# Attention's normalisation: the reciprocal of the sums as a power on GpSimd

### Which function is being tuned?

```python
s = jnp.einsum('bqhd,bkhd->bhqk', q[:, start:end], k[:, :end]).astype(jnp.float32) * scale
p = jax.nn.softmax(jnp.where(causal, s, -jnp.inf), axis=-1)
outs.append(jnp.einsum('bhqk,bkhd->bqhd', p.astype(v.dtype), v[:, :end]))
...
y_a = mla_attention(...) * jax.nn.silu(z_a)
y_b = spatial_gating(u, v, ...) * jax.nn.silu(z_b)
merged = (jax.nn.sigmoid(g_a) * jnp.einsum('bsc,cd->bsd', y_a, w_oa[l])
          + jax.nn.sigmoid(g_b) * jnp.einsum('bsc,cd->bsd', y_b, w_ob[l]))
x = layer_norm(DN_ALPHA * x + jnp.einsum('bsd,de->bse', merged, w_out[l]), ln_g[l], ln_b[l])
```

### What was edited?

ScalarE copies the sums instead of taking their logarithm, and no longer takes an exponential at the end of a pair. GpSimd raises the 128x512 tile of sums to the power -1, with a column of -1 broadcast along the row as the second operand (the column epsq is written anew for it), and then multiplies as before. The plan's model of the order of work gets other times for the two engines; it only sets the order of steps.

```diff
-                    act += 1510
-                    pool = max(pool, act + SIGNAL) + 6100
+                    pool = max(pool, act + SIGNAL) + 10000
...
+            w.wait_ge(a_r, 16)
+            e.memset(epsq[:], -1.0).then_inc(g_rd, 1)
+            w.wait_ge(g_rd, 1)
+
             def gated(u):
                 pp = u // 2
                 c, h, p, orow, drow = heads(u)
-                w.wait_ge(a_rd, pp + 1)
+                w.wait_ge(a_ln, u + 1)
+                e.tensor_tensor(out=L2[pp % 2], in0=L2[pp % 2], in1=epsq[:, 0:1].broadcast_to([128, 512]), op=ALU.pow).then_inc(g_rd, 1)
+                w.wait_ge(g_rd, pp + 2)
                 e.tensor_tensor(out=L2[pp % 2], in0=L2[pp % 2], in1=za[:, p, ts(c)], op=ALU.mult).then_inc(g_ya, 1)
...
-                    e.activation(out=L2[pp % 2][orow, :], in_=ps[drow, 2 + u % 2, :], func=AF.Ln).then_inc(a_ln, 1)
-                    if u % 2 == 1:
-                        w.wait_ge(a_ln, u + 1)
-                        e.activation(out=L2[pp % 2], in_=L2[pp % 2], func=AF.Exp, scale=-1.0).then_inc(a_rd, 1)
+                    e.activation(out=L2[pp % 2][orow, :], in_=ps[drow, 2 + u % 2, :], func=AF.Copy,
+                                 scale=1.0).then_inc(a_ln, 1)
```

More of the change, by code:

```diff
@@ L290, in build @@
         d_row = [sem("d_row%d" % i) for i in range(NU)]
-        g_kpe, g_mask = sem("g_kpe"), sem("g_mask")
+        g_kpe, g_mask, g_rd = sem("g_kpe"), sem("g_mask"), sem("g_rd")
         g_cast, g_const, g_rot, g_rs, g_vn, g_uz, g_ya, g_add, g_ln, g_rf = (sem(n) for n in (
@@ L302, in build @@
             "a_sin", "a_lat", "a_r", "a_k", "a_vv", "a_qn", "a_v", "a_zb", "a_u", "a_za"))
-        a_exp, a_ln, a_rd, a_m, a_sq = (sem(n) for n in (
-            "a_exp", "a_ln", "a_rd", "a_m", "a_sq"))
+        a_exp, a_ln, a_m, a_sq = (sem(n) for n in (
+            "a_exp", "a_ln", "a_m", "a_sq"))
         v_rope, v_rw, v_zero, v_one, v_cn, v_kpe, v_k, v_vv, v_qn, v_qx, v_b2 = (sem(n) for n in (
```

### What does the profiler show before the change?

How to read it: one execution, slowest core, us unless ns; L and a number is a source line. 1 busy time by engine, 2 the same in 40 slices (tenths; PEclk the granted TensorE clock), 3 DMA queues, 4 the chain that set the end, 5 groups by cost and what they waited for, 6 DMA issues and landing times.

```text
span 728.4 us, 11345 instructions; the slowest of 8 cores (724.4 to 728.4 us)
## 1 busy us (share of the span) xinstructions
PE 644.4 (88%) x3150; PEld 287.8 (40%) x3210; DVE 428.0 (59%) x672; ACT 378.5 (52%) x658; POOL 236.3 (32%) x245
## 2 busy tenths in 40 slices
PE   3898979959979978999999999879999999999990
PEld 1343324424434444444443344324444444444440
DVE  4755778723453578888888888602222222226997
ACT  0566774664533368878878788873222222222332
POOL 4663324544440114211111111113344444442433
PEclk9999999969998989999999999999999999999996
DMA  8973044302221000010000000000655544503533
GB/s 242 304 239 102 14 103 118 101 7 74 66 83 34 29 3 0 3 59 1 2 1 1 2 1 1 1 1 1 202 173 174 165 128 138 141 7 107 183 145 144
DMA packets 26636, 60.14 MB, mean 83 GB/s; under 512 B 3152, under 2 KB 14928, under 8 KB 26448
## 3 DMA queue, kind: packets, MB, share of 16 engines
q1 hardware_dynamic: 26144, 58.96, 26.7%
q10 hardware_dynamic: 432, 0.45, 0.3%
HBM read 48.85 MB, written 8.39 MB: 79 GB/s over the span
## 4 chain that ended last, share of the span: by engine, by line
PE 66%; DVE 11%; issue 10%; ACT 8%; DMA 3%; POOL 1%; DVEq 0%; SPq 0%; ACTq 0%; POOLq 0%
PE ps L645 28%; PE ps L879 9%; PE ps L844 6%; PE ps L892 6%; PE ps L918 4%; PE ps L914 4%; ACT tmp L1058 3%; PE ps L930 2%; DMA wst<-xTc 2%; PE ps L660 2%; DVE xTb L1323 2%; DVE xTb L1308 2%; ACT ZA L1024 2%; DVE ZA L1220 1%; DVE mx L1270 1%
## 5 line engine op out<-in xcount | busy, mean ns | idle before, releaser
L645 PE MATMUL ps<-xTb,wbf 128*128 128x512 bf16 x874 | 208.4, 388 | 14.2 <-ACT tmp L1012 4.5
L1058 ACT ACTIVATE tmp<-ps 128x512 bf16<-128x512 f32 (+1 forms) x320 | 159.0, 531 | 41.9 <-PE ps L879 19.1
L645 PEld LDWEIGHTS ps<-xTb,wbf 128*128 128x128 bf16 x896 | 87.1, 99 | 118.8 <-issue 21.6
L879 PE MATMUL ps<-qT,kT 97*128 97x512 bf16 (+1 forms) x320 | 109.9, 349 | 21.9 <-ACT tmp L1058 17.0
L1270 DVE TENSOR_REDUCE mx<-ps 128x2 f32<-128x1024 f32 x96 | 113.6, 1215 | 5.2 <-PE ps L844 3.4
L892 PE MATMUL ps<-tmp,Vp 128*128 128x512 bf16 (+3 forms) x299 | 96.4, 346 | 0.3
L1294 DVE SCALAR_TENSOR_TENSOR Vp<-Vp,ps 128x512 f32<-128x512 f32 x32 | 22.0, 688 | 126.6 <-PE ps L918 126.6
L844 PE MATMUL ps<-kT,qT 96*128 96x512 bf16 (+2 forms) x320 | 89.9, 350 | 2.8 <-DVE mx L1270 1.9
L598 POOL TENSOR_TENSOR tmp<-tmp,ZA 128x512 f32<-128x512 f32 x16 | 20.2, 1265 | 193.3 <-ACT tmp L1067 190.5
L1274 DVE TENSOR_REDUCE mx<-ps 128x1 f32<-128x128 f32 (+3 forms) x128 | 56.7, 484 | 37.8 <-PE ps L847 37.2
L879 PEld LDWEIGHTS ps<-qT,kT 97*128 97x128 bf16 x320 | 30.9, 97 | 96.7 <-issue 84.6
(11 more groups left out here) (142 smaller groups left out, 849.8 us busy)
## 6 DMA issues: line engine op xcount, KB each, us to landing
wst<-w_g SPq DMA_DIRECT2D x36, 512.0 KB, 4.1
out<-xTb SPq DMA_DIRECT2D x15, 512.0 KB, 2.7
wst<-w_o SPq DMA_DIRECT2D x8, 512.0 KB, 6.9
qT<-x SPq DMA_DIRECT2D x8, 512.0 KB, 6.7
wst<-xTc SPq DMA_DIRECT2D x7, 512.0 KB, 8.9
qT<-xTc SPq DMA_DIRECT2D x6, 512.0 KB, 10.3
wst<-w_v SPq DMA_DIRECT2D x4, 512.0 KB, 6.9
qT<-nmT SPq DMA_DIRECT2D x128, 0.2 KB
```

Source lines behind the costliest of these rows:

```text
L645: i = e.matmul(dst, lhsT=lhsT[:, dk, :], rhs=xTb[:, dk, ts(tc)], start=dk == 0, stop=dk == 7)
L879: i = e.matmul(ps[:, slot % 2, c0:512], lhsT=kT[0:97, h, j * 128:(j + 1) * 128], rhs=qT[0:97, h, c * 512 + c0:(c + 1) * 512], start=True, ...
L1058: e.activation(out=PT[slot % NP][:, c0:512], in_=ps[:, slot % 2, c0:512], func=AF.Exp, scale=QSCALE).then_inc(a_exp, 1)
```

### How fast was the old version?

| what | value |
|---|---|
| time, median of 3 runs | 731.0 us (729.54 to 732.96) |
| the profiled execution's own time | 730.13 us |
| its span on the slowest core | 728.4 us |
| cores, span | 724.4 to 728.4 us |
| busy of the span | TensorE 88%, VectorE 59%, ScalarE 52%, GpSimd 32% |
| from 330 to 380 us (attention), busy of 50 us | TensorE 46.13, VectorE 42.98, ScalarE 39.49, GpSimd 7.59 us |
| granted TensorE clock there | 1.00 |
| chain that ended last, by engine | TensorE 66%, VectorE 11%, issue 10%, ScalarE 8%, DMA 3%, GpSimd 1% |

### What did the forecast say?

The prediction took TensorE to bound attention before and GpSimd after the change: 16 pairs of 20 + 2.7 = 22.7 us from about 267 us end at 630 instead of 491.7 us, adding 139 us for 870 us; range 735 to 1400 us.

### Did it help?

The edit cost 152.8% of the run time.

The time went from 730.27 us (median of 4 runs) to 1846.62 us (median of 4 runs): 2.5277 times as long, 95% interval 2.5213 to 2.5341, 1116 us more. Medians here are of all runs, while ratios leave out the slow ones, in which the cores of one die show a lower granted clock (one of the four after the change, 1879.38 us). The profiled execution's span is 1844.9 us against 728.4 us.

A forecast was written before the change was run, and what follows sets the result against it.

The forecast's parts named there:

- What bounds the stretch after the change: In attention, GpSimd sets the pace at 22.7 us per pair against 14.7 us; ScalarE's copies, its exponentials and TensorE wait behind.
- the price of the power: GpSimd's power of a 128x512 tile, estimated at 20 us, 40 ns per column, between 1.6 us and 177 us.
- The sum built on that price: GpSimd in attention: 16 x 22.7 = 363 us from about 267 us to 630 us, adding 139 us, 870 us in all.
- The range: Whole kernel's time: 8 times in 10 between 735 and 1400 us, each microsecond of the power's price moving it 16 us.
- The rival, faster at 727 us: In attention, surplus paid once, GpSimd's 4.3 us per pair hidden, some 4 of ScalarE's 10.1 us show; chance of faster 0.14.

### Why was the prediction wrong?

The main cause of the measured time is the price of one instruction. GpSimd's power of a 128x512 tile takes 81.92 us, 65 times a multiplication of the same tile (1.27 us), and 16 of them run one behind the other, 1310.7 us. With a multiplication put in the power's place and all else of the change kept, the kernel took 728.52 us, 0.997 of the time before (0.995 to 0.9991).

- **What bounds the stretch after the change: right.** The prediction had GpSimd set the pace through the two buffers of sums, with ScalarE's copies waiting, its exponentials behind them and TensorE behind those. The trace shows that chain: 954 us of ScalarE's idle time before the copies are ended by GpSimd's last product of a pair, and 966 us of TensorE's before the scores by the exponentials. GpSimd itself has no idle time after its first power.
- **The step that failed: the price of the power.** "I take a value between, near their geometric mean of 17 us and rounded up: 20 us, 40 ns per column" was too low by a factor of 4.1: measured are 81.92 us for 512 columns, 41.12 for 256 and 20.72 for 128, so 159 ns per column and 0.3 us per instruction. The one row that bore on it was a power of a single column, 567 ns against 221 ns for an addition. Paid for each column, the surplus of 346 ns makes 177 us; paid once, 1.6 us. The measured price is about half of the upper bound and 51 times the lower one: a power is paid anew for every column, with 159 of the 346 ns, and only the rest of the single column's surplus is paid once. The geometric mean treated both bounds as equally good, though the lower one assumed that a power costs no more per column than a multiplication, which no row supported.
- **The sum built on that price: right but for one small term.** The prediction added 16 times a pair's time on GpSimd to the start of attention, and behind it a last stage as long as before. With 81.92 us in place of 20 its sum gives 870 + 16 x 61.92 = 1861 us, 14 us above the measured time. Those 14 us are the last stage: from GpSimd's last product to the end it fell from 236.7 to 222.8 us, because TensorE had begun it while the last powers ran. The sum was also tried near the assumed price: with the power taken of only 128 of the 512 columns, 20.72 us each, the kernel took 869.37 us. That this is almost the 870 us forecast for 20 us is in part luck, since for 20.72 us the sum gives 881 us, and the shorter last stage takes the excess away again. From there to the full tile the time grew by (1846.62 - 869.37) / (81.92 - 20.72) = 15.97 us per microsecond of the power, where "16 us" was forecast.
- **The range: too narrow for what was known.** Its upper end of 1400 us stood for a power of about 54 us by that slope. The prediction's own upper bound of 177 us would have been about 3365 us. The doubt about the price was seen, but not carried into the range.
- **The rival, faster at 727 us: its condition failed, its size was nearly right.** It needed a power so cheap (1.6 us) that it is hidden in GpSimd's idle time. The multiplication in its place, 1.04 us, is such a case and gave 728.52 us. In it the time from the first pair's gating to the last one's is 488.99 - 269.67 = 219.3 us, against 489.05 - 267.91 = 221.1 us before: of the 10.1 us of exponentials that ScalarE no longer does, some 2 us show (2 to 3 on the eight cores). TensorE is 92% busy there (202.82 of 220 us), so most of what ScalarE gave up probably fell into waits that bounded nothing; that was not tested.

The new order of steps, the copy in place of the logarithm and the extra instruction on GpSimd are no part of the loss, as the kernel with the multiplication shows (728.52 us with all three in it).

### What carries over to other kernels?

Before work goes to an idle engine, find the price of that very operation, at that very width, and set it against the time between two calls; here pairs came 5.4 to 24 us apart, 3.9 us of GpSimd's time per pair was hidden (with a multiplication in the power's place) and 84.7 us was not. An operation seen on one column only has that column's surplus times the columns as its upper bound, and a plan should stand that bound until a second width shows how much of the surplus is paid once. One operation can cost 65 times another of the same shape on the same engine; when it takes longer than the time between two calls, the time grows by the whole excess for each call, since two buffers only shift the wait.

### What did the runs show of the hardware?

GpSimd's power took 159 ns per column and 0.3 us per instruction (20.72, 41.12 and 81.92 us for 128, 256 and 512 columns), the same for 64 and 128 partitions and for exponents of -1 and +1. The single column's 0.57 us lies 0.1 us above that line. The wide powers were all of sums of exponentials; whether the price depends on the base was not measured. A multiplication by a broadcast column took 1.04 us for 128x512, and one with two full tiles 1.26 us.

While TensorE waited for GpSimd, its granted clock fell. Windows after, one over a power in the middle and one over the last stage (span, busy us of TensorE, its weight loads, VectorE, ScalarE and GpSimd, then the granted clock):

```profile
core 0: us, PE busy (x) PEld busy (x) DVE busy (x) ACT busy (x) POOL busy (x), PEclk, DMA share, GB/s
...
437.00:521.00 84.00, 9.07 (x45) 4.38 (x45) 6.61 (x11) 6.87 (x14) 83.71 (x3) 0.54 0.00 0
1622.00:1845.00 223.00, 203.19 (x918) 91.87 (x936) 98.01 (x139) 59.61 (x90) 96.05 (x93) 0.96 0.41 140
```

Near 0.5 of full speed is the lower of its two levels, 1.2 GHz; in the first of these stretches TensorE worked 9 of 84 us. Just behind a wait of 67 us, at 862.26 us, a matmul of 512 columns took 0.63 us, and at 866.43 us one took 0.38 us. Its busy time over the span rose from 644.4 to 672.8 us. In attention that is hidden behind GpSimd, whose own time accounts for the whole stretch from 267 to 1622 us.
